# TensorE multiplies a constant tile with itself at eighteen waits of a decoder step

## The chip, the cores and the metric

The kernel runs on the eight cores of one Trainium2 chip, one program on each, with no exchange between them. The metric is the device time of the slowest core in microseconds.

## The reference

One inference step of a one-layer hybrid decoder, on 4 prompts of 2048 tokens and 128 samples of 8 tokens, with a model width of 2048:

```
h   = rms_norm(x);  proj = h @ w_in               # u, v, z, xBC, dt
v   = layer_norm(gelu(v));  gate = gelu(u) * (tril(W_s) v + b)      # in chunks of 128 tokens
xBC = silu(causal_conv(xBC));  dt = softplus(dt)
y   = ssd_scan(x, dt, a, B, C) + d * x            # chunks of 128, 32 heads of 64, state of 128
y   = group_rms_norm(y * silu(z))
x   = x + rms_norm([gate | y] @ w_out)
x   = x + rms_norm(conv_ffn(rms_norm(x)))         # up 2048 -> 2 x 5632, conv, gelu * u, down
```

The outputs are the two results and the states of the scan and of the convolutions.

## The kernel before

Each core takes a half of one prompt (after a light pass over the tokens ahead of it, of which only the scan's state is wanted) and 16 of the 128 samples. Activations lie transposed, features on the partitions and tokens in the free dimension. Matrix products are in bf16 with float32 sums in the eight PSUM banks; means over features are float32 products with a constant tile (`c2048`, `c512`), and `onesb` is a 128x128 bf16 tile of ones, set by VectorE at the very start (line 2157; TensorE's program starts when `init`, line 2160, is done).

The work is cut into sixteen stages, in this order: `n1`, `L1`, `L2` (first norm and the light pass), then for token group A and then B `x` (the projection for x, B, C, with `pe_dt` ahead of it), `z`, `s` (scan together with the v projection), `g` (gate) and `w` (output projection), then `up` for both, `dA` and `dB`. Every engine has its own program, written out by hand in that order; semaphores join them. An engine may run at most one stage ahead of the others (`stage_start`, line 348). Weights go through four slots of 1 MB, refilled by DMAs that GpSimd issues when TensorE has freed a slot.

The TensorE functions that matter here, with the wait at which the change does something:

- `pe_first` (line 515): norm mean of the first 256 tokens (`pe_norm`, product at line 425), then two half units of the projection (line 508) that wait for VectorE's normalised tile `hT` and the first weights.
- `pe_norm` (line 416): waits for the sum of squares (`nacc`) and for the reading of the mean before it (`nrs`).
- `pe_dt` (line 435): 64 or 80 products of 32 columns (line 442) into bank 5, ahead of the large products of `pe_xunit` (line 491).
- `pe_halo` (line 632) and `pe_halo_mean` (line 653), in `sA` alone: small products for the two tokens ahead of group A (lines 636 to 650, some with 2 columns), and a mean of 32 float32 passes with 2 columns (line 658).
- `pe_ssd` (line 673): 16 steps in A, 20 in B. A step is `front` (transposes at line 706, segment sums at lines 718 to 721, `Rp` at line 732, `yo` at line 738), `diagonal` (line 750), `state` (line 764), `mean` (line 774) and one unit of the v projection (`pe_vunit`, line 670). `mean` of a step comes two steps later, so at the end of the stage the last one stands alone and waits for VectorE, GpSimd and ScalarE.
- `pe_gate` (line 801): u projection (line 847), the rows of the bias (line 821), and `spatial` (lines 833 to 837), whose first call waits for VectorE's `Q`. In B, products for the samples' decays (line 810) and states (line 882) come first or between.
- `pe_wout` (line 897, products at line 909); in B the first column chunk of four features, then `pe_sample_mean` (line 868), then the second chunk.
- `pe_chain_mean` (line 933, product at line 944): the mean for a normalisation over features, called between units of other work, as in `pe_up` (products at line 965).

A wait is a line of this form ahead of a product, and all that stands behind it on TensorE stands still too:

```python
            pe.wait_ge(aq.h, aq.of("sq", g, s))
            if s:
                pe.wait_ge(aq.h, aq.of("ln", "rst", g, s - 1))
            for b in range(4):
                o = pe.matmul(ps[:, 1, 0:128], c512[:, :], m["sq0"][:, b * 128:(b + 1) * 128], start=(b == 0), stop=(b == 3))
```

Of the kernel before, what the change touches and what calls it, by code (L numbers as in the profile page):

```python
# [104 lines left out]
def emit(nc, tables, strict):  # L105
# [296 lines left out]
    def pe_pair(pe, n0, two, *freed):  # L402
# [9 lines left out]
        return region[freed[1:]]  # L412

    NT = {"L1": ((3, 7), (8, 13)), "L2": ((1, 6), (7, 12))}

    def pe_norm(pe, g, p):
        w = PIECES[g][p][1]
        pe.wait_ge(dq.h, dq.of("nacc", g, p))
        if (g, p) != ("L1", 0):
            pe.wait_ge(aq.h, aq.of("ln", "nrs", *norm_before(g, p)))  # L420
        n = 8 if g == "L1" else 4
        for k in range(n):
            if k == 4:
                pe.wait_ge(aq.h, aq.of("nsq", g, p, 3))
            o = pe.matmul(ps[:, 4, 0:w], c2048[:, :], NQ(g, p)[:, k // 4, k % 4, 0:w], start=(k == 0), stop=(k == n - 1))
        o.then_inc(sx.h, sx.ev("nmean", g, p))
# [8 lines left out]
    def pe_dt(pe, g):  # L435
        h, t0 = H[g], TB[g]
        pe.wait_ge(dq.h, dq.of("hT", g, 1))
        if g == "L1":
            pe.wait_ge(wdt_in.h, wdt_in.of("wdt"))
        for i in range(NTILE[g]):  # L440
            for k in range(16):
                o = pe.matmul(ps[:, 5, i * 32:(i + 1) * 32], h[:, k, t0 + i * 128:t0 + (i + 1) * 128],
                              wdt[:, k * 32:(k + 1) * 32], start=(k == 0), stop=(k == 15))
        o.then_inc(sx.h, sx.ev("dt", g))
# [70 lines left out]
    def pe_first(pe):  # L515

        pe_norm(pe, "L1", 0)
        pe.wait_ge(dq.h, dq.of("hT", "L1", 0))
        early[0] = pe_w(pe)
# [111 lines left out]

    def pe_halo(pe):
        pe.wait_ge(dq.h, dq.of("rhs7"))
        pe.wait_ge(dq.h, dq.of("csT", "A"))
# [10 lines left out]
        for b in range(16):  # L645
            o = pe.matmul(ps[:, 4, 2 * b:2 * b + 2], Sb[:, b * 128:(b + 1) * 128], CT["A"][:, b // 4, 0:2])
        o.then_inc(sx.h, sx.ev("yo7"))
        pe.wait_ge(dq.h, dq.of("Lh7"))
        for h in range(32):
# [23 lines left out]
    def pe_ssd(pe, g):  # L673
# [3 lines left out]
        if g == "A":  # L677
            pe_halo(pe)
            pe.wait_ge(aq.h, aq.of("etot", g))
        else:  # L680
            pe.wait_ge(de.h, de.of("z", g, 15, 1))
            pe.wait_ge(aq.h, aq.of("rs", "x", "A"))
            pe.wait_ge(aq.h, aq.of("Ejx"))
# [14 lines left out]
        def front(s):  # L698
            i, q = s // 4, s % 4
            t0, kd = tcol(g, i), skind(g, i)  # L700
            if q == 0:
                pe.wait_ge(ae.h, ae.of("Bt", g, i))
            else:
# [38 lines left out]
        def diagonal(s):  # L742
            i, q = s // 4, s % 4
            pe.wait_ge(dq.h, dq.of("Lh", g, 2 * s + 1))
            if s:
# [21 lines left out]
        def mean(s):  # L767
            if skind(g, s // 4) == "s":
                return
            pe.wait_ge(aq.h, aq.of("sq", g, s))  # L770
            if s:
# [27 lines left out]
    def pe_gate(pe, g):  # L799
        t = GT[g]  # L800
        pe.wait_ge(de.h, de.of("D", g, 4 * SSDT[g] - 1))
        pe.wait_ge(de.h, de.of("Stadd", g, 15))
# [21 lines left out]
        def spatial(h):  # L824
            if h == 0:
                pe.wait_ge(de.h, de.of("Q", g, 15))
                pe.wait_ge(dq.h, dq.of("ws", g))
# [71 lines left out]
    def pe_wout(pe, g):  # L899
# [12 lines left out]
        if g == "B":  # L912
# [4 lines left out]
            for f in range(4):  # L917
                W.append(pe_w(pe))
                unit(f, 0, W[f])
            pe_sample_mean(pe)  # L920
            pe.wait_ge(dq.h, dq.of("yout", g, 19))
            for f in range(4):
# [10 lines left out]
    def pe_chain_mean(pe, g, which):  # L933

        if (which, g) == ("x", "A"):
            pe.wait_ge(po.h, po.of("accx", 15))
        else:
            pe.wait_ge(dq.h, dq.of("acc", which, g))
        acc = FI[g]["acc"] if which == "f" else CH[g]["acc"]
# [1846 lines left out]
```

## Time and profile before

| | |
|---|---|
| median of three runs | 2508.21 us (2506.29 to 2509.51) |
| the profiled execution | 2520.77 us |
| its span, slowest core (core 0) | 2519.2 us (eight cores: 2498.0 to 2519.2) |
| TensorE products, weight loads | 2301.6 us (91%), 1486.7 us (59%) |
| VectorE, ScalarE, GpSimd | 1360.8 us (54%), 866.3 us (34%), 681.6 us (27%) |
| mean granted TensorE clock, core 0 | 0.967 of full speed |
| chain that ended last | PE 72%, DVE 11%, issue 6%, DMA 5% |

Times in the profile are microseconds from the start of the span. PE is TensorE's products, PEld its weight loads, DVE VectorE, ACT ScalarE, POOL GpSimd. The granted clock is the share of full speed that TensorE was given; over a stretch it is a mean. Durations of products are modelled: in a row that merges several, the stretch from the first start to the last end is the better measure.

### The profile page before, as it was taken

The numbers are of one execution on the slowest core, as the hardware profiler recorded it, in microseconds if no ns is written. First come the engines' busy times: TensorE is split into PE (matmuls) and PEld (weight loads), VectorE is DVE, ScalarE is ACT, GpSimd is POOL, SyncE is SP. The second block draws the span as 40 slices with busy tenths as digits, with TensorE's granted clock in tenths as the row PEclk, the third lists the DMA queues.
The fourth block names the chain that finished last, engine by engine and source line by source line (L and its number), as shares of the span: only waits on it lengthen the run. The fifth ranks groups of instructions, "written<-read, shape, count | busy, mean of one in ns | idle before, by whom it ended". The sixth has DMA issues, their size and how long they took to land.

```text
span 2519.2 us, 44634 instructions; the slowest of 8 cores (2498.0 to 2519.2 us)
## 1 busy us (share of the span) xinstructions
PE 2301.6 (91%) x15886; PEld 1486.7 (59%) x15985; DVE 1360.8 (54%) x2729; ACT 866.3 (34%) x1590; POOL 681.6 (27%) x757
## 2 busy tenths in 40 slices
PE   4888999889998898877999999999999999999994
PEld 3467886557445565555667544555555675446763
DVE  3757434775234734875321485888888975000113
ACT  2655532552225633543121342333333332011110
POOL 1336522550002723641200230222221210010223
PEclk8999998999998999998999999999999999999997
DMA  8775687934986875856668998766655896987997
GB/s 194 151 159 111 124 161 132 116 95 132 185 159 125 190 138 97 126 126 203 151 119 172 174 192 159 163 159 160 159 142 134 179 177 127 172 153 125 182 178 156
DMA packets 83338, 381.55 MB, mean 151 GB/s; under 512 B 9904, under 2 KB 18352, under 8 KB 58032
## 3 DMA queue, kind: packets, MB, share of 16 engines
q0 software_dynamic: 43952, 283.27, 62.2%
q1 hardware_dynamic: 34560, 78.63, 11.8%
q10 hardware_dynamic: 4608, 16.78, 1.7%
q8 instruction: 132, 2.16, 0.4%
q14 instruction: 86, 0.70, 0.1%
HBM read 576.88 MB, written 59.85 MB: 253 GB/s over the span
## 4 chain that ended last, share of the span: by engine, by line
PE 72%; DVE 11%; issue 6%; DMA 5%; ACT 3%; POOL 1%; DVEq 0%; SPq 0%; POOLq 0%; ACTq 0%
PE psum L965 23%; PE psum L988 10%; PE psum L909 10%; PE psum L491 7%; PE psum L847 5%; PE psum L623 5%; PE psum L670 4%; DMA t_wslot<-w_down 1%; DMA t_x1r<-x_A 1%; DVE t_caccb L1639 1%; DMA x_B<-t_mo 1%; DVE t_mix L1836 1%; PE psum L1008 1%; DVE t_hL L1594 1%; DVE t_fa L2041 1%
## 5 line engine op out<-in xcount | busy, mean ns | idle before, releaser
L965 PE MATMUL psum<-t_h,t_wslot 128*128 128x512 bf16 (+2 forms) x4209 | 699.1, 327 | 6.8 <-DVE t_h L2011 3.2
L965 PEld LDWEIGHTS psum<-t_h,t_wslot 128*128 128x128 bf16 x4224 | 410.8, 97 | 295.0 <-issue 10.1
L988 PE MATMUL psum<-t_actT,t_wslot 128*128 128x321 bf16 (+1 forms) x1936 | 328.0, 332 | 10.0 <-DMA t_wslot<-w_down 8.3
L1480 ACT ACTIVATE t_fa<-psum,t_cpk 128x510 f32<-128x510 f32 (+2 forms) x264 | 175.5, 670 | 432.3 <-PE psum L965 321.3
L988 PEld LDWEIGHTS psum<-t_actT,t_wslot 128*128 128x128 bf16 x1936 | 189.9, 98 | 148.4 <-issue 15.8
L909 PE MATMUL psum<-t_mix,t_wslot 128*128 128x321 bf16 (+1 forms) x1525 | 258.8, 332 | 5.8 <-ACT t_accw L1429 3.1
L909 PEld LDWEIGHTS psum<-t_mix,t_wslot 128*128 128x128 bf16 x1536 | 152.2, 99 | 111.1 <-issue 7.8
L2108 DVE TENSOR_TENSOR t_accf<-t_accf,t_sqf 128x510 f32<-128x510 f32 (+2 forms) x32 | 23.7, 739 | 330.6 <-ACT t_sqf L1508 330.6
L2041 DVE SCALAR_TENSOR_TENSOR t_fa<-psum,t_cpk,t_fa 128x510 f32<-128x510 f32 (+2 forms) x264 | 150.3, 569 | 88.3 <-ACT t_fa L1480 87.4
L2228 POOL TENSOR_TENSOR t_cacc<-t_cacc,t_caccb 128x512 f32<-128x512 f32 (+2 forms) x88 | 116.9, 1330 | 223.9 <-DVE t_caccb L1639 145.4
L2052 DVE SCALAR_TENSOR_TENSOR t_fa<-psum,t_cpk,t_fa 128x510 f32<-128x510 f32 (+2 forms) x264 | 150.4, 570 | 19.7 <-DVE t_fa L2041 1.8
L2218 POOL DMA_DIRECT2D t_wslot<-w_up x62 | 34.8, 561 | 439.3 <-PE psum L965 398.1
L1639 DVE SCALAR_TENSOR_TENSOR t_cacc<-psum,t_cpk,t_cacc 128x512 f32<-128x512 f32 (+2 forms) x88 | 65.8, 748 | 138.3 <-ACT t_caccb L1170 71.9
L1504 ACT COPY t_fo<-psum 128x321 f32<-128x321 f32 (+1 forms) x48 | 23.0, 479 | 325.3 <-PE psum L988 296.6
L491 PE MATMUL psum<-t_hL,t_wslot 128*128 128x258 bf16 (+2 forms) x888 | 134.1, 308 | 0.6 <-issue 0.2
L491 PE MATMUL psum<-t_hB,t_wslot 128*128 128x322 bf16 (+1 forms) x768 | 113.0, 307 | 15.2 <-DVE t_cacc L1647 15.2
L2218 POOL DMA_DIRECT2D t_wslot<-w_down x64 | 34.1, 533 | 296.3 <-PE psum L988 251.7
L1165 ACT ACTIVATE t_cacc<-psum,t_cpk 128x512 f32<-128x512 f32 (+2 forms) x88 | 70.9, 805 | 114.2 <-PE psum L491 104.2
L491 PEld LDWEIGHTS psum<-t_hL,t_wslot 128*128 128x128 bf16 x896 | 87.2, 100 | 36.1 <-issue 0.8
L491 PEld LDWEIGHTS psum<-t_hB,t_wslot 128*128 128x128 bf16 x768 | 75.0, 99 | 53.4 <-issue 21.5
L491 PE MATMUL psum<-t_hA,t_wslot 128*128 128x259 bf16 (+1 forms) x768 | 87.3, 274 | 4.6 <-DVE t_caccb L1639 4.6
L1971 DVE TENSOR_TENSOR t_accw<-t_accw,t_sqw 128x512 f32<-128x512 f32 (+1 forms) x30 | 22.8, 759 | 123.1 <-ACT t_sqw L1429 123.0
(313 smaller groups left out, 3603.1 us busy)
## 6 DMA issues: line engine op xcount, KB each, us to landing
t_wslot<-w_up POOLq DMA_DIRECT2D x62, 1024.0 KB, 11.3
t_wslot<-w_in POOLq DMA_DIRECT2D x60, 1024.0 KB, 9.7
t_wslot<-w_down POOLq DMA_DIRECT2D x64, 704.0 KB, 8.3
t_wslot<-w_out POOLq DMA_DIRECT2D x32, 1024.0 KB, 11.9
t_wslot<-w_v POOLq DMA_DIRECT2D x16, 1024.0 KB, 10.3
t_wslot<-w_ub POOLq DMA_DIRECT2D x16, 1024.0 KB, 6.6
t_sj<-sstT POOLq DMA_DIRECT2D x32, 512.0 KB, 10.5
o_sst_s<-t_sj ACTq DMA_DIRECT2D x32, 512.0 KB, 6.6
```

The lines of the kernel that those rows point to most:

```text
L491: o = pe.matmul(psf[:, r0:r0 + n], W[:, (half * 16 + k) * 128:(half * 16 + k + 1) * 128], H[g][:, k, c0:c0 + n], start=(k == 0), stop=(k = ...
L623: o = pe.matmul(bk[:, 0:n], W[:, kk * 128:(kk + 1) * 128], H[g][:, k, c0:c0 + n], start=(k == 0), stop=(k == 15))
L670: o = pe.matmul(bk, h[:, k, c0:c0 + 128], W[:, (k % 8) * 512:(k % 8 + 1) * 512], start=(k == 0), stop=(k == 15))
L847: o = pe.matmul(bk[:, 0:n], W[:, kk * 128:(kk + 1) * 128], H[g][:, k, c0:c0 + n], start=(k == 0), stop=(k == 15))
L909: o = pe.matmul(bk[:, 0:n], W[:, k * 128:(k + 1) * 128], mix[g][:, k, c0:c0 + n], start=(i == 0), stop=(i == 31))
L965: o = pe.matmul(bk[:, 0:n], W[:, kk * 128:(kk + 1) * 128], h[:, k, c0:c0 + n], start=(k == 0), stop=(k == 15))
L988: o = pe.matmul(bk[ck][:, 0:n], W[:, k * 128:(k + 1) * 128], actT[g][:, kk, c0:c0 + n], start=(kk == 0), stop=(kk == 43))
L1480: a.activation(fa[q][z][:, o0:o0 + w], pb("fconv", g, c, z, ck)[:, 2:2 + w], AF.Identity, bias=fcw[:, ch, 3:4], scale=fcw[:, ch, 2:3]).the ...
L1639: o = v.scalar_tensor_tensor(out, src, w(3 - d), out, MUL, ADD)
L2041: v.scalar_tensor_tensor(out, bk[:, 1:1 + npr], w(1), out, MUL, ADD).then_inc(dq.h, dq.ev())
L2052: o = v.scalar_tensor_tensor(out, bk[:, 0:npr], w(0), out, MUL, ADD)
L2228: pl.tensor_tensor(cacc[u % 3][:, o:npr], cacc[u % 3][:, o:npr], caccb[g][u % 2][:, o:npr], ADD).then_inc(po.h, po.ev("conv", g, c))
```

## The change

A new helper, `pe_warm(pe, bank, n)`, issues `n` products of the tile of ones with itself, read four times over to make 512 columns, into the whole of a PSUM bank. Nobody reads them; the next product into that bank overwrites them. It is called ahead of waits, 223 products in 18 calls as the program runs. Some waits are moved ahead of a call, so that the bank's last reader is done. No other product, and nothing on another engine, is changed.

```diff
+    def pe_warm(pe, bank, n):
+        for _ in range(n):
+            pe.matmul(ps[:, bank, :], onesb[:, :], mk(onesb[:, :], [(0, 4), (1, 128)]), start=True, stop=True)
...
     def pe_norm(pe, g, p):
         w = PIECES[g][p][1]
-        pe.wait_ge(dq.h, dq.of("nacc", g, p))
         if (g, p) != ("L1", 0):
             pe.wait_ge(aq.h, aq.of("ln", "nrs", *norm_before(g, p)))
+        if (g, p) == ("L2", 0):
+            pe_warm(pe, 4, 7)
+        pe.wait_ge(dq.h, dq.of("nacc", g, p))
...
     def pe_dt(pe, g):
+        if g in BEHIND:
+            pe.wait_ge(aq.h, aq.of("etot", BEHIND[g]))
+        pe_warm(pe, 5, {"L1": 0, "L2": 6, "A": 8, "B": 15}[g])
         pe.wait_ge(dq.h, dq.of("hT", g, 1))
...
     def pe_first(pe):
+        pe_warm(pe, 7, 36)
         pe_norm(pe, "L1", 0)
+        pe_warm(pe, 7, 30)
         pe.wait_ge(dq.h, dq.of("hT", "L1", 0))
...
     def pe_halo(pe):
+        pe.wait_ge(aq.h, aq.of("etot", "A"))
+        pe_warm(pe, 5, 7)
         pe.wait_ge(dq.h, dq.of("rhs7"))
...
         o.then_inc(sx.h, sx.ev("yo7"))
+        pe_warm(pe, 5, 6)
         pe.wait_ge(dq.h, dq.of("Lh7"))
...
         if g == "A":
             pe_halo(pe)
-            pe.wait_ge(aq.h, aq.of("etot", g))
         else:
+            pe_warm(pe, 5, 6)
             pe.wait_ge(de.h, de.of("z", g, 15, 1))
...
             if q == 0:
+                if (g, i) == ("B", 0):
+                    pe_warm(pe, 7, 10)
                 pe.wait_ge(ae.h, ae.of("Bt", g, i))
...
         def diagonal(s):
+            if s >= 18:
+                pe_warm(pe, 7, 7)
             pe.wait_ge(dq.h, dq.of("Lh", g, 2 * s + 1))
...
         def mean(s):
+            if s == 15:
+                pe.wait_ge(de.h, de.of("yo", g, 15))
+                pe_warm(pe, 7, 28 if g == "A" else 16)
             pe.wait_ge(aq.h, aq.of("sq", g, s))
...
     def pe_gate(pe, g):
+        if g == "B":
+            pe_warm(pe, 7, 5)
         pe.wait_ge(de.h, de.of("D", g, 4 * SSDT[g] - 1))
...
         def spatial(h):
             if h == 0:
+                if g == "A":
+                    pe_warm(pe, 6, 7)
                 pe.wait_ge(de.h, de.of("Q", g, 15))
...
             pe_sample_mean(pe)
+            pe_warm(pe, 6, 12)
             pe.wait_ge(dq.h, dq.of("yout", g, 19))
...
         else:
+            if (which, g) == ("x", "B"):
+                pe.wait_ge(aq.h, aq.of("rs", "m", g))
+                pe_warm(pe, 6, 10)
             pe.wait_ge(dq.h, dq.of("acc", which, g))
```

## Rows read from the trace of the kernel before

**Rows 1.** The head of the page: span, and TensorE's busy time and share.

```profile
span 2519.2 us, 44634 instructions; the slowest of 8 cores (2498.0 to 2519.2 us)
PE 2301.6 (91%) x15886; PEld 1486.7 (59%) x15985; DVE 1360.8 (54%) x2729; ACT 866.3 (34%) x1590; POOL 681.6 (27%) x757
```

**Rows 2.** Stretches: busy time (x count), then clock; the sum is over all 23 at half.

```profile
402.00:419.50 17.50, 15.43 (x104) 12.42 (x106) 3.92 (x14) 5.70 (x14) 3.28 (x4) 0.51 0.70 132
...
1129.00:1132.50 3.50, 3.50 (x23) 2.34 (x22) 3.50 (x11) 0.60 (x1) 0.00 (x0) 0.52 0.02 9
...
sum 148.00, PE 117.61 PEld 74.72 DVE 56.43 ACT 41.24 POOL 35.58; mean PE 5.11 PEld 3.25 DVE 2.45 ACT 1.79 POOL 1.55
...
1575.00:2120.00 545.00, 542.67 (x3471) 339.08 (x3501) 459.93 (x1093) 180.74 (x284) 121.80 (x115) 1.00 0.70 155
```

**Rows 3.** Timeline of TensorE (start, length, idle before): 512 columns at either clock.

```profile
68.27 3.62 PE L491 MATMUL psum<-t_hL,t_wslot 128*128 128x512 bf16 x16
...
972.61 0.63 PE L720 MATMUL psum<-t_nsel,t_csT 128*128 128x512 bf16 x1
973.04 0.63 PE L721 MATMUL psum<-t_Mnbp,t_identb 128*128 128x512 bf16 x1
```

**Rows 4.** Timeline of TensorE and, last, of ScalarE in the first stage.

```profile
14.31 6.42 PE L425 MATMUL psum<-t_nq,t_c 128*128 128x256 f32 x16 [14.31 <-DVE t_nq L1583]
29.97 5.36 PE L508 MATMUL psum<-t_hL,t_wslot 128*128 128x256 bf16 x32 [9.24 <-DMA t_wslot<-w_in]
35.16 3.62 PE L425 MATMUL psum<-t_nq,t_c 128*128 128x256 f32 x16
...
20.27 1.06 ACT L1091 ACTIVATE t_nq<-t_xst 128x1024 f32<-128x1024 f32 x1 [0.46 <-DMA t_xst<-xl]
```

**Rows 5.** Timeline of TensorE, core 0 in `L1`, `L2`, `xA`; last core 1 in `L1`.

```profile
81.97 1.97 PE L425 MATMUL psum<-t_nq,t_c 128*128 128x256 f32 x8 [2.02 <-ACT t_xsl L1202]
...
140.04 1.75 PE L442 MATMUL psum<-t_wdt,t_hL 128*128 128x32 bf16 x64 [1.66 <-DVE t_hL L1594]
...
244.86 1.88 PE L442 MATMUL psum<-t_wdt,t_hA 128*128 128x32 bf16 x64 [2.13 <-POOL t_h L2252]
...
79.81 2.89 PE L425 MATMUL psum<-t_nq,t_c 128*128 128x256 f32 x8 [2.02 <-ACT t_xsl L1202]
```

**Rows 6.** Timeline of TensorE in the halo of `sA`.

```profile
403.03 0.99 PE L650 MATMUL psum<-t_Lh,t_xdt 128*128 128x2 bf16 x32 [1.76 <-DVE t_Lh L1740]
...
406.96 6.82 PE L658 MATMUL psum<-t_t,t_c 128*128 128x2 f32 x32
```

**Rows 7.** Timeline of TensorE at the end of `sA` and in `gA`; last VectorE.

```profile
566.07 2.05 PE L774 MATMUL psum<-t_sq,t_c 128*128 128x128 f32 x8 [6.76 <-ACT t_rst L1109]
569.12 9.01 PE L847 MATMUL psum<-t_hA,t_wslot 128*128 128x257 bf16 x64 [1.00 <-ACTq L356]
...
583.14 0.59 PE L833 MATMUL psum<-t_wsTp,t_gv 128*128 128x128 bf16 x4 [2.00 <-DVE t_Q L1900]
...
578.46 4.22 DVE L1900 SCALAR_TENSOR_TENSOR t_Q<-psum,t_cpk,t_Q 128x128 f32<-128x128 f32 x16 [1.14 <-PE psum L821]
```

**Rows 8.** Timeline of TensorE in `xB`, `sB`, `gB`, `wB` and `up`.

```profile
761.62 2.30 PE L442 MATMUL psum<-t_wdt,t_hB 128*128 128x32 bf16 x80 [3.77 <-DVEq L356]
...
971.95 0.43 PE L706 MATMUL psum<-t_identb,t_xs 128*128 128x128 bf16 x4 [2.65 <-ACT t_Bt L1331]
...
1128.26 1.22 PE L774 MATMUL psum<-t_sq,t_c 128*128 128x128 f32 x8 [4.02 <-ACT t_rst L1109]
...
1139.22 0.87 PE L750 MATMUL psum<-t_Lh,t_xdtp 128*128 128x128 bf16 x8 [2.29 <-DVE t_ysS L1819]
...
1153.83 0.57 PE L882 MATMUL psum<-t_CT,t_sjb 128*128 128x8 bf16 x16 [4.19 <-DMA t_sjb<-sstb]
...
1273.45 16.77 PE L909 MATMUL psum<-t_mix,t_wslot 128*128 128x321 bf16 x100 [3.08 <-ACT t_accw L1429]
...
1507.61 2.06 PE L944 MATMUL psum<-t_accw,t_c 128*128 128x321 f32 x4 [2.73 <-DVE t_accw L1990]
```

## The prediction

> **What bounds the kernel now.** I began with the head of the page [rows 1]: TensorE is busy for 2301.6 of 2519.2 us, so this kernel is TensorE's program with short holes in it, and a microsecond taken out of that program is worth about a microsecond as long as nothing else sets the pace just there. The profiled execution took 2520.8 us (2519.2 of span and 1.6 around it); the three runs have a median of 2508.2. I work out a saving in the execution and take it off the median.
>
> Then the table of stretches by clock [rows 2]. The granted clock has two levels here, 1.00 and 0.50 (2.4 and 1.2 GHz). The long dense stretch from 1575 to 2120 us runs wholly at 1.00. I scanned the span in half-microsecond steps: outside the idle end there are 23 stretches at 0.50, together 148 us with their edges, and TensorE is busy in 117.6 us of them. That is the purse: at most half of it, 59 us, could ever be saved. Every stretch begins during or just after a hole or a run of very small products. What a product costs on each level is in [rows 3]: sixteen 512-column products in 3.62 us, 0.22 us each at full clock; two of them start 0.43 us apart at half.
>
> Last the order of TensorE's work at each place where the diff adds products [rows 4 to 8], for the length of the hole, what ends it, and the level behind it. I compared these holes on all eight cores: within 0.05 us they are nearly all the same, but the clock behind them isn't: core 0 waits 2.02 us at 81.97 and goes on at 1.00 (8 products in 1.97 us), core 1 waits the same 2.02 us and needs 2.89 us for them [rows 5].
>
> **The change, part by part.** It adds 223 products of 512 columns (18 fills), about 49 us of TensorE at 0.22 us, and removes nothing. They all stand in TensorE's own queue, so a fill costs nothing only while the hole behind it is longer. Fill against hole: 7 in 2.02, 6 in 1.66, 8 in 2.13 [rows 5]; 6 in 1.76 [rows 6]; 28 in 6.76, 7 in 2.00 [rows 7]; 15 in 3.77, 10 in 2.65, 16 in 4.02, 7 in 2.29, 12 in 3.08, 10 in 2.73 [rows 8]. The tightest are 28 in 6.76 and 15 in 3.77: they fit if a product takes less than 0.241 and 0.251 us. At 0.22 all fit. The fills that I have no row for (7 at the halo, 7 in the first diagonal, 6 at the start of the B scan, 5 at the B gate) are of the same proportions. The moved waits cost nothing: the decay exponentials and the 15th `yo` eviction are done microseconds before, hidden behind whole units of products; no DMA and no queue but TensorE's is touched.
>
> Where a fill spares a half-clock stretch, I count half of the large products in it, and ask who is late next:
> - First stage [rows 4]. The 36 products run before 14.31, from the memset of the ones on (about 2 us), so even at 0.43 us (15.4 us) they end near 17.5. Sixteen products at 14.31 take 6.42 us and the same sixteen at 35.16 take 3.62, so the first mean may end 2.8 us earlier; worth nothing, since ScalarE still has two squares ahead of its reading, the first at 20.27 behind a DMA. The 30 then fill 6.6 us of a wait that ends with a weight DMA at 29.97; 2.6 to 5.5 us stay empty, and [rows 6] and [rows 8] have the clock at half behind holes of 2 to 3 us. Bounds 0 and 1.7 (half of 3.4 us of cold products); I take 0.5.
> - L2 norm, L2 dt: core 0 is at full clock behind both, 0. On a core like 1 up to 2. I take 0 for core 0.
> - A dt [rows 5]: the 64 small products hardly care (1.88 against 1.75 us); behind them 2.3 us of large ones at half clock: 1.2.
> - Halo [rows 2, 6]: 17.5 us at half, the largest stretch. But its middle is 6.82 us of products with 2 columns, and no row shows such a run at full clock behind a fill. If the clock holds through it, it takes about half (3.3) and the products around it save 4.3: 7.6. If it falls again as soon as they start, only what lies between is saved, and ScalarE's evictions pace that. 1.0, nearer the lower end, because the clock did not rise once during those 6.82 us; range 0 to 7.6.
> - Mean of step 15 and gate A [rows 7]: the mean takes 2.05 us at half clock (1.0 saved), the 64 products of 257 columns behind it 9.01, where 64 halves of 0.22 are 7.1 (1.9). VectorE is the next one late: its row at 578.46 had waited 1.14 for TensorE, so of the 2.9 only 1.0 + 1.1 go through: 2.1. First spatial product of A: 32 products of 257 columns behind it at half, 1.6.
> - B dt [rows 8]: 3.6 us of large products at half: 1.8.
> - Start of the B scan: from 971.95 to 975.5 all at half: 1.7.
> - Tail of the B scan [rows 2, 8]: VectorE is busy 3.50 of 3.50 us at 1129, so it sets the pace, 0.7 (0 to 1.8). Gate B: nothing; TensorE stands 4.19 us at 1153.83 for a DMA that starts when VectorE ends the scan, and arrives no earlier.
> - Output projection B: 6.1 us of products behind 1273.45 at half: 3.0. The x mean of B: 2.06 us at half clock, on the way to VectorE's normalisation: 1.0; what TensorE saves beyond it is taken back by its later wait for that.
>
> Sum: 0.5 + 1.2 + 1.0 + 2.1 + 1.6 + 1.8 + 1.7 + 0.7 + 3.0 + 1.0 = 14.6 us. The execution would take 2506.2, the median 2493.6.
>
> A rule speaks against so much. By the rows the cold stretches cost up to 59 us, 2.3% of the span [rows 1, 2]. The Trainium skill (TensorE: Matmul & The Clock Gate, Part 1) says that the ramp's penalty is under 1% of a typical kernel's span and is not to be fitted, as it varies from run to run. By it the whole purse would be 25 us and my share of it, a quarter, 6.3 (2502, inside the range). The trace holds more than the rule allows; cores 0 and 1 at the L2 norm bear out its second half.
>
> **Rivals.**
> A, *a fill outlasts its hole* (slower). Place: all 18 fills, above all 28 in 6.76 us. If the fills ran at 0.43 us, the overruns would be 5.2 there, 2.6 at B dt, 2.8 at the B mean, 3.5 at the 30 (which would end at 33.5), 2.0 and 1.5 at the last two and about 11 elsewhere: 28.6, so 2537. It decides from 0.25 to 0.29 us a product. For it: single-value data and an unchanged stationary tile say nothing about how the chip's clock counts them. Against: each fill starts behind dense work at full clock, except the first. 0.04.
> E, *the constant products don't hold the clock* (the change doesn't do what it says). The clock falls at the same instants as before. Core 0's falls some 3.2 us into the hole of 6.76; 13 of 28 products would be slow, an overrun of 2.1; with the 30 of the first stage 3.6 in all: 2508 to 2512. Against: nothing in the rows sets one product apart from another of its size, and behind dense work all of them run at full clock [rows 3]. 0.06.
> B, *the cold stretches move*. Each later product starts at another moment, and [rows 5] show that the same hole costs one core 2 us and another nothing. Four new ones at 1.7 on the slowest core give back 6.8: 2500. 0.13.
> C, *another engine takes it*. Only dt A, dt B, projection B and the spatial product are paced by TensorE alone: 1.2 + 1.8 + 3.0 + 1.6 = 7.6, so 2501. For it: VectorE's row at 1129. 0.09.
> D, *the halo stays warm too*, with the first stage and the L2 norm at their upper bounds: 14.6 + 6.6 + 1.2 + 2 = 24.4, so 2484. 0.08.
>
> **How the numbers follow.** The forecast has 0.60, its own range is 2489 to 2498. About 0.2% (5.0 us) is what a measurement of this kernel can tell from none, so faster begins below 2503.2. The forecast, B, C and D hold 0.90 and lie there, less 0.02 for a B or C worse than priced: 0.88. E and that 0.02 lie within the bound, 0.08; A is 0.04. The range takes in B and C and most of D: 2485 to 2503.
>
> **What would show it.** The stretches at 0.50 behind 566, 583, 761, 972, 1129, 1139 and 1273 are gone, those at 57, 156, 480, 641, 808, 1153, 1241, 1542 and 2142 remain; the mean clock rises from 0.967 to about 0.98; the mean of step 15 takes some 1.0 us instead of 2.05; fills step by 0.22 us and a hole is left behind each; the 2-column run of the halo takes either 6.8 or about 3.5 us. I am wrong if TensorE goes from a fill into its product without a hole, if the clock falls inside fills, or if the mean clock rises and the span does not follow.

## The result, and the profile after

The change is faster by 0.4%: the ratio of the kernel after to the kernel before, run on the same chip, is 0.9963 [0.9950, 0.9975], and in a second timing 0.9958 [0.9944, 0.9973]. On the 2508.2 us of before that is 2499 us and 2498 us, a saving of 9 to 11 us where I forecast 14.6 (2493.6). The stated range (2485 to 2503) held it and the sign was right; a third of the sum is missing.

The head of the page of the kernel after:

```profile
span 2510.5 us, 45184 instructions; the slowest of 8 cores (2490.2 to 2510.5 us)
...
PE 2366.6 (94%) x16208; PEld 1511.8 (60%) x16208; DVE 1367.9 (54%) x2729; ACT 867.2 (35%) x1590; POOL 681.6 (27%) x757
```

TensorE is busy for 65 us more than before [rows 1], of which 49 are the fills. But this page shows core 5, and the spans and mean clocks of the cores, which I read next, say that it is not a core to compare with:

```profile
core 0: 2496.3 us, clock 0.979
...
core 4: 2508.2 us, clock 0.962
core 5: 2510.5 us, clock 0.963
```

In this execution cores 4 and 5 ran at 0.81 of full clock from 9 to 266 us, which the second timing's profile does not have and kernels without a fill can have (experiment 3), so below I compare the other six cores and all eight of the second profile. Their mean clock is 0.975 to 0.986, against 0.965 to 0.969 before: the "about 0.98" that I forecast.

Core 0 of the kernel after, the products of TensorE in order (line 417 is the fill; start, duration, count, and in brackets the hole ahead with what ended it):

```profile
2.57 9.97 PE L417 MATMUL psum<-t_onesb 128*128 128x512 bf16 x36 [2.57 <-DVE t_csT L2190]
...
16.00 6.64 PE L417 MATMUL psum<-t_onesb 128*128 128x512 bf16 x30
...
27.30 5.26 PE L518 MATMUL psum<-t_hL,t_wslot 128*128 128x256 bf16 x32 [4.66 <-DMA t_wslot<-w_in]
...
232.94 0.22 PE L571 MATMUL psum<-t_xdl,t_BtL 128*128 128x128 bf16 x1
...
235.28 3.47 PE L417 MATMUL psum<-t_onesb 128*128 128x512 bf16 x8 [2.13 <-POOL t_h L2282]
238.55 1.81 PE L452 MATMUL psum<-t_wdt,t_hA 128*128 128x32 bf16 x64
...
400.47 6.83 PE L673 MATMUL psum<-t_t,t_c 128*128 128x2 f32 x32
...
552.76 6.21 PE L417 MATMUL psum<-t_onesb 128*128 128x512 bf16 x28
559.70 1.13 PE L796 MATMUL psum<-t_sq,t_c 128*128 128x128 f32 x8 [0.73 <-ACT t_rst L1139]
561.83 7.23 PE L873 MATMUL psum<-t_hA,t_wslot 128*128 128x257 bf16 x64 [1.00 <-ACTq L356]
...
570.37 0.61 PE L845 MATMUL psum<-t_wsTp,t_onesb 128*128 128x128 bf16 x8 [1.31 <-DMA t_Q<-bsp]
572.14 0.38 PE L845 MATMUL psum<-t_wsTp,t_onesb 128*128 128x128 bf16 x4 [1.16 <-DVE t_Q L1930]
...
573.42 3.19 PE L417 MATMUL psum<-t_onesb 128*128 128x512 bf16 x7
576.41 0.56 PE L859 MATMUL psum<-t_wsTp,t_gv 128*128 128x128 bf16 x4
...
748.52 3.40 PE L417 MATMUL psum<-t_onesb 128*128 128x512 bf16 x15 [0.47 <-issue]
751.82 2.15 PE L452 MATMUL psum<-t_wdt,t_hB 128*128 128x32 bf16 x80
```

The same on core 3, at the gate:

```profile
568.47 0.61 PE L845 MATMUL psum<-t_wsTp,t_onesb 128*128 128x128 bf16 x8
571.01 0.38 PE L845 MATMUL psum<-t_wsTp,t_onesb 128*128 128x128 bf16 x4 [1.94 <-DVE t_Q L1930]
...
572.27 1.67 PE L417 MATMUL psum<-t_onesb 128*128 128x512 bf16 x7
574.47 0.38 PE L859 MATMUL psum<-t_wsTp,t_gv 128*128 128x128 bf16 x4 [0.53 <-DVE t_Q L1930]
```

Read four things here. Ahead of the mean of step 15 all is as forecast: 28 products in 6.21 us, a hole of 0.73 left, the mean in 1.13 us where [rows 7] have 2.05, the 64 gate products in 7.23 where they had 9.01. At 235.28 it is not: the hole of 2.13 us is still there *ahead* of the eight fill products, they take 3.47 us, and the dt products start right behind them. At 573.42 on core 0 seven products take 3.19 us, 0.43 apiece, behind three holes (1.31, 1.16 and 0.65 of VectorE); on core 3, where the first of them is absent, they take 1.67. And the halo's 32 small products take 6.83 us, as before [rows 6].

To see where the time went I set twenty landmarks (first products of the stages and of the steps in question) and took the mean of each stretch over the cores. The spread between two profiles of one kernel is some 0.5 us per stretch, in a few 1.5. "Before" is the mean of the kernel before and of the one with the waits alone (first experiment), "after" that of the two profiles of the change.

| from | to | before | after | difference |
|---|---|---|---|---|
| L1's norm for L2 | L2 dt | 59.2 | 58.4 | -0.8 |
| L2 dt | A dt | 102.2 | 103.5 | +1.3 |
| A dt | halo | 155.7 | 155.1 | -0.6 |
| halo | mean of step 15, A | 165.0 | 164.9 | -0.1 |
| mean of step 15, A | u products | 2.9 | 2.1 | -0.9 |
| u products | first spatial, A | 14.2 | 14.1 | -0.1 |
| first spatial, A | projection, A | 57.5 | 56.2 | -1.3 |
| projection, A | B dt | 120.9 | 119.4 | -1.6 |
| B dt | B scan | 209.7 | 207.4 | -2.3 |
| B scan | B `Rp` of the samples | 171.9 | 170.8 | -1.1 |
| B `Rp` | samples' mean, B | 118.0 | 118.9 | +0.9 |
| samples' mean, B | `up` | 137.5 | 134.8 | -2.7 |
| `up` | x mean, B | 107.5 | 107.5 | 0 |

Together with the stretch ahead of these, from the dt of L1 on (-0.1), that is -9.5 us. A fill that overruns lengthens the stretch that ends at its place; what it spares lies in the next.

The clock did what I forecast, and the time did not follow all the way. In the same profiles TensorE's busy time at half clock is 109 us a core before and 62 after. If all of that were on the path, half of the difference, 23 us, would be saved; 9 to 11 came. Between B dt and the B scan, for one, 7.8 us at half clock are gone, for 2.3 us of time; between the B scan and `Rp` 7.0, for 1.1.

### The profile page after: what moved, and what is told of

The parts are those of the page before. It is cut to its first block, busy times and chain, and to the rows that moved or that the text cites. A ratio compares the mean times of both kernels' runs of the same rounds, so it can differ in the third digit from the quotient of the medians.

```text
span 2510.5 us, 45184 instructions; the slowest of 8 cores (2490.2 to 2510.5 us)
## 1 busy us (share of the span) xinstructions
PE 2366.6 (94%) x16208; PEld 1511.8 (60%) x16208; DVE 1367.9 (54%) x2729; ACT 867.2 (35%) x1590; POOL 681.6 (27%) x757
## 4 chain that ended last, share of the span: by engine, by line
PE 74%; DVE 9%; issue 7%; DMA 5%; ACT 3%; POOL 1%; SPq 0%; DVEq 0%; POOLq 0%; ACTq 0%
PE psum L995 23%; PE psum L935 10%; PE psum L1018 10%; PE psum L501 9%; PE psum L635 5%; PE psum L873 5%; PE psum L685 4%; DMA t_wslot<-w_down 1%; DMA t_x1r<-x_A 1%; DMA t_xst<-xl 1%; DVE t_mix L1866 1%; DMA x_B<-t_mo 1%; PE psum L1038 1%; DVE t_cacc L1677 1%; DVE t_fa L2071 1%
## 5 line engine op out<-in xcount | busy, mean ns | idle before, releaser
L995 PE MATMUL psum<-t_h,t_wslot 128*128 128x324 bf16 (+2 forms) x4224 | 697.8, 326 | 5.3 <-DVE t_h L2041 3.3
L501 PE MATMUL psum<-t_hL,t_wslot 128*128 128x258 bf16 (+2 forms) x896 | 159.1, 345 | 0.0
L501 PEld LDWEIGHTS psum<-t_hL,t_wslot 128*128 128x128 bf16 x896 | 96.0, 109 | 49.5 <-issue 34.7
```

The costliest lines, as they stand in the source:

```text
L501: o = pe.matmul(psf[:, r0:r0 + n], W[:, (half * 16 + k) * 128:(half * 16 + k + 1) * 128], H[g][:, k, c0:c0 + n], start=(k == 0), stop=(k = ...
L995: o = pe.matmul(bk[:, 0:n], W[:, kk * 128:(kk + 1) * 128], h[:, k, c0:c0 + n], start=(k == 0), stop=(k == 15))
```

## The experiments

All kernels compute the whole of the reference. Ratios are to the kernel before, on the same chip.

**1. The waits alone.** All fills are empty, the moved waits stay.

```diff
-        for _ in range(n):
+        for _ in range(0):
```

> All waits stand where the change put them, but no product is added. If the added products make the change's gain (my theory), this kernel takes the time of the one before within 0.2%, and its mean clock is 0.966 to 0.969 as before. If the moved waits did it, it is faster by about 0.4%, as the change. If the moved waits cost, it is slower, and the products are worth more than the change's 9 us.

Measured: 0.9995 [0.9984, 1.0007]; mean clock 0.967 to 0.974, a little above the 0.966 to 0.969 expected. Moving the waits is worth nothing that the interval can show (4 us at most), so the effect is the fills'.

**2. The A dt fill ahead of its wait.** The hole at 235 is ended by GpSimd's `t_h` copy; that wait stands in `pe_xmain`, one line ahead of the call of `pe_dt`, and so ahead of the fill.

```diff
     def pe_dt(pe, g):
...
         pe_warm(pe, 5, {"L1": 0, "L2": 6, "A": 8, "B": 15}[g])
+        if g == "A":
+            pe.wait_ge(po.h, po.of("hA"))
...
     def pe_xmain(pe, g):
-        if g == "A":
-            pe.wait_ge(po.h, po.of("hA"))
         pe_dt(pe, g)
```

> The 8 products of the A dt now stand ahead of the wait for GpSimd's copy of the halo (2.13 us) instead of behind it. Theory 1: in the change they overran by their whole length, 1.7 us at full and up to 3.5 us at half clock, since that wait stands ahead of pe_dt. Then this kernel is faster than the change by 1.7 to 4 us (ratio to before 0.9947 to 0.9957 where the change had 0.9963), the fill begins within 0.3 us of the last product of L2, and the large products behind the dt run at full clock. Theory 2, the missing half of the gain is cold stretches that only moved: the ratio stays at 0.996, and a stretch at half clock turns up behind the next hole (about 276 us) whatever is done here.

Measured: 0.9946 [0.9928, 0.9965]. The same place on core 4 of this kernel:

```profile
242.42 0.22 PE L573 MATMUL psum<-t_xdl,t_BtL 128*128 128x128 bf16 x1
...
243.21 1.89 PE L417 MATMUL psum<-t_onesb 128*128 128x512 bf16 x8 [0.57 <-ACT t_caccb L1200]
244.93 1.76 PE L454 MATMUL psum<-t_wdt,t_hA 128*128 128x32 bf16 x64
```

From the product before the hole to the first dt product is 2.51 us, and the fill runs at full clock. In experiment 3, which has the fill where the change has it, it is 5.4 us (core 5):

```profile
239.99 0.22 PE L569 MATMUL psum<-t_xdl,t_BtL 128*128 128x128 bf16 x1
...
242.28 3.23 PE L417 MATMUL psum<-t_onesb 128*128 128x512 bf16 x8 [2.07 <-POOL t_h L2280]
245.35 1.75 PE L452 MATMUL psum<-t_wdt,t_hA 128*128 128x32 bf16 x64
```

And in experiment 4, which has no fill there, 2.46 us (core 1):

```profile
241.51 0.22 PE L567 MATMUL psum<-t_xdl,t_BtL 128*128 128x128 bf16 x1
...
243.97 1.88 PE L450 MATMUL psum<-t_wdt,t_hA 128*128 128x32 bf16 x64 [2.24 <-POOL t_h L2273]
```

So the fill as the change has it costs 2.9 us at the place, and ahead of the wait 0.05. On all eight cores of experiment 2 this distance is 2.51 us; on the undisturbed cores of the change it is 4.0 to 5.7. The interval of the whole kernel (0.9946 against 0.9963 and 0.9958) overlaps those of the change; it is the rows that show it. The gain behind the fill is smaller than I had counted even so: no product there is at half clock any more, but from A dt to the halo it is 155.4 us, where before has 155.7.

**3. No fills in the first stage.**

```diff
-        pe_warm(pe, 7, 36)
         pe_norm(pe, "L1", 0)
-        pe_warm(pe, 7, 30)
```

> The change without the 36 and 30 products of the first stage. Forecast in the prediction: they are worth 0.5 us (0 to 1.7), so this kernel takes the change's time or up to 0.07% more. Rival: dense products on all cores from 2.5 us on are what brought the 0.81 clock on cores 4 and 5 of the change's profile from 9 to 266 us (13 us of span); then without them no run has a pair of cores at 0.962 mean clock, and the median is lower than the change's by 1 to 3 us.

Measured: 0.9957 [0.9944, 0.9969], no worse than the change. In it TensorE is busy for 3.9 us at reduced clock between 20 and 38 us, with the fills 3.8, before 4.1 (means of the cores). The 30 products end at 22.64 and the weights come at 27.30; in the 4.66 us between, the clock falls again. 66 of the 223 products are for nothing. As for the rival in the expectation: none of these six executions has a pair of cores at a low clock, but one of experiment 1, which adds no product at all, has (0.953 and 0.954 on cores 6 and 7, 0.968 to 0.971 on cores 0 to 3). So the dense start is not needed for it.

**4. Seven fills** (88 products): the mean of step 15 and the first spatial product of A, B dt, the two at the start of the B scan, projection B and its x mean. The others are deleted, as

```diff
-        if s >= 18:
-            pe_warm(pe, 7, 7)
```

> Only 88 of the 223 products in the seven fills to which the prediction gave most: 28 at the mean of step 15 of A, 7 at A's first spatial product, 15 at B's dt, 6 and 10 at the start of B's scan, 12 in B's output projection, 10 at B's x mean. The prediction's terms for them sum to 11.2 us. By the trace of the change the spatial fill fell into half clock and the gate's gain stopped at a DMA of the bias, so I expect 2.1 -> 1.2 and 1.6 -> 0.8, in all about 9 us: ratio 0.9960 to 0.9968, as good as or better than the change, since the A dt fill is left out (+1.7 to 3.3) and so are gains of about 2 us at the L2 norm on cores like core 1. If all fills carry alike, it has 88/223 of the change's gain, 0.9985.

Measured: 0.9968 [0.9952, 0.9983]. At the end of the B scan (136 to 178 us behind its first transpose) TensorE is busy for 8.8 us at half clock, as before (8.4), against 1.3 and 0 in the two profiles of the change; at 80 to 100 us the cold stretch is back. Yet the time differs from the change by no more than the intervals allow. The table's stretches say why: against the change 1.9 us are won ahead of A dt, where the overrun is gone, and 0.9 are lost at the L2 norm, 0.6 behind A dt and 1.1 in the B scan. VectorE paces TensorE at the end of that scan ([rows 2], 1129), so the half clock there costs no more.

**5. Fills where the profile of the change still shows half clock.** Experiments 2 and 3, and new fills: 12 products ahead of unit 8 of B's projection for x, B and C, 14 ahead of the light pass's transposes, one behind each of the first 15 products of the halo mean (two passes each), and some ahead of the gates' rows and first and last spatial products.

```diff
                               start=(b == 0), stop=(b == 3))
+                if (gq, b) != (3, 3):
+                    pe_warm(pe, 5, 1)
...
+            if g == "B" and u == 8:
+                pe_warm(pe, 4, 12)
...
+                    pe_warm(pe, 6 if g == "A" else 7, 4 if r == 2 else 2)
```

> The version that the first four runs point to: the change without the 66 products of the first stage, the A dt fill ahead of its wait, and seven new fills (14 ahead of the first transpose of L1, 12 at the 9th unit of B's x projection, 1 between each two of the halo mean's 16 products, 4 and 2 between the bias rows in A and B, 7 at B's first spatial product, 5 at the last spatial product of A and B). Theory 1 (what counts is whether a fill starts in the hole and TensorE is next late): half-clock products fall from 62 to 68 us (the two best so far) to about 45 a core, the halo mean takes about 5 instead of 6.8 us and the products behind it run at full clock (2.6 us saved), the spatial product of A comes 1 us earlier; in all 4 to 8 us faster than the A dt variant's 0.9946, so 0.9915 to 0.9935. Theory 2 (cold stretches only move): the halo segment gains, the others give back what they gain, 0.994 to 0.995. A fill that overran would show in the segment table as 0.2 to 2.6 us.

Measured: 0.9924 [0.9903, 0.9945], faster than the change (0.9958 [0.9944, 0.9973] beside it), with mean clocks of 0.983 to 0.988:

```profile
span 2487.5 us, 45192 instructions; the slowest of 8 cores (2476.1 to 2487.5 us)
```

TensorE's busy time at reduced clock, mean per core: 113.5 us before, 61.2 in the second profile of the change, 38.0 here. The halo mean is now decided by the clock at which it starts. Core 0:

```profile
401.06 0.28 PE L675 MATMUL psum<-t_t,t_c 128*128 128x2 f32 x2
401.20 0.38 PE L417 MATMUL psum<-t_onesb 128*128 128x512 bf16 x1
...
406.36 0.28 PE L675 MATMUL psum<-t_t,t_c 128*128 128x2 f32 x2
407.06 0.38 PE L739 MATMUL psum<-t_csT,t_selc 128*128 128x128 bf16 x4 [0.42 <-ACT t_rs L1145]
```

Core 2:

```profile
399.51 0.42 PE L675 MATMUL psum<-t_t,t_c 128*128 128x2 f32 x2
399.79 0.59 PE L417 MATMUL psum<-t_onesb 128*128 128x512 bf16 x1
...
409.50 0.42 PE L675 MATMUL psum<-t_t,t_c 128*128 128x2 f32 x2
410.35 0.58 PE L739 MATMUL psum<-t_csT,t_selc 128*128 128x128 bf16 x4 [0.42 <-ACT t_rs L1145]
```

With 15 large products in between, core 0 needs 5.6 us where the small ones alone took 6.8, and goes on at full clock (4 products in 0.38). Core 2 started at half, stayed there, and needs 10.4. Core 5 is like core 2 and cores 4 and 7 like core 0; on cores 1, 3 and 6 the clock fell just ahead of the run and rose again inside it (6.4 to 6.6 us).

**6. The fill ahead of the mean of step 15 doubled**, to measure what a product costs once the cover is gone.

```diff
-                pe_warm(pe, 7, 28 if g == "A" else 16)
+                pe_warm(pe, 7, 56 if g == "A" else 16)
```

> 56 products instead of 28 ahead of the mean of step 15 of A. The hole holds 6.76 us, 56 products at 0.216 us take 12.1. If a product costs its full-clock time and nothing hides an overrun (the prediction's rival A, priced by itself), the mean of step 15 starts 5.3 us later than in the change, that is 7.7 + 5.4 = about 13 us behind the step before it, and the rest of the program follows at the same distances. If ones-products took more than 0.216 us each, it is more; if the queue let the mean pass them, nothing.

Measured: one execution of 2504.2 us, no interval. Core 0:

```profile
548.51 12.25 PE L417 MATMUL psum<-t_onesb 128*128 128x512 bf16 x56
560.60 1.05 PE L796 MATMUL psum<-t_sq,t_c 128*128 128x128 f32 x8
```

From the first fill product to the mean is 12.09 us, in the change 559.70 - 552.76 = 6.94. The 28 products add 5.15 us and the hole is gone, so a product costs 12.09 / 56 = 0.216 us. The 28 of the change leave 0.73 us of their hole free. The x mean of B comes 4.9 us later than in the change (1496.9 against 1492.0 us, means of the cores), so nothing behind hides such an overrun.

**7. Narrow products**: twice as many, but of 2 columns.

```diff
-        for _ in range(n):
-            pe.matmul(ps[:, bank, :], onesb[:, :], mk(onesb[:, :], [(0, 4), (1, 128)]), start=True, stop=True)
+        for _ in range(2 * n):
+            pe.matmul(ps[:, bank, 0:2], onesb[:, :], onesb[:, 0:2], start=True, stop=True)
```

> The same fills at the same places with twice as many products, each of 2 columns instead of 512. If it is the streamed columns that hold the clock, the clock falls as in the kernel before at the mean of step 15 of A, B's dt, the start of B's scan and B's output projection (mean clock 0.966 to 0.97, 105 to 114 us of half-clock products a core), and the A dt costs only 0.5 us more. If a TensorE that is merely issuing products and loading weights is enough, mean clock is 0.98 as in the change.

Measured: one execution of 2507.3 us, mean clocks 0.969 to 0.971, TensorE busy at half clock for 103 us a core (95 to 112; 113 before). Core 0:

```profile
553.59 1.54 PE L417 MATMUL psum<-t_onesb 128*128 128x2 bf16 x56
560.52 2.05 PE L796 MATMUL psum<-t_sq,t_c 128*128 128x128 f32 x8 [5.39 <-ACT t_rst L1139]
...
563.57 9.66 PE L873 MATMUL psum<-t_hA,t_wslot 128*128 128x257 bf16 x64 [0.99 <-ACTq L356]
```

56 narrow products fill only 1.54 us of the hole; the mean takes its 2.05 us as without any fill, and the gate 9.66 where before has 9.01 [rows 7]. So the narrow fills do not do the wide ones' work. This does not separate width from time, as they were both short and narrow. At A dt they cost 0.3 us.

**8. The change once more**, on the chip of experiments 5 to 7.

> The change as it is, on the same chip and beside the same runs of before as the kernel with more fills. 0.9955 to 0.9970 if the first measurement holds. Its profile also tells whether cores at 0.81 from 9 to 266 us belong to it (then a pair of cores shows it again) or were a disturbance.

Measured: 0.9958 [0.9944, 0.9973], slowest core 2495.3 us, with none at 0.81 for long. The first timing was no outlier.

**9. One step further**: experiment 5, with three fill products ahead of the halo mean's step (`front(0)` of A), and 3 or 7 ahead of the fifth unit of the v projection, where VectorE's `t_raw` leaves holes of some 2 us in both scans; with the kernel of experiment 5 beside it.

```diff
+                elif (g, i) == ("A", 0):
+                    pe_warm(pe, 5, 3)
...
             if vt is not None and q == 3:
+                pe.wait_ge(de.h, de.of("yo", g, s))
+                pe_warm(pe, 7, 3 if (g, i) == ("A", 3) else 7)
                 pe_vunit(pe, g, vt, 4, Wa, Wb)
```

> The kernel with more fills, and eleven more: 3 products ahead of the first x transpose of A's scan (its hole of 0.81 us; on core 2 the clock had fallen there, and the filled halo mean then took 10.4 us instead of the 5.6 of core 0), and 7 (3 in the last of A) ahead of the fifth v unit of each of the eight tiles, whose hole is 2.1 us. Theory 1: on all eight cores the halo mean takes 5.4 to 5.8 us, so the segment from the halo mean to the mean of step 15 and the B scan shrink by some 4 and 2 us: 3 to 6 us faster than the kernel with more fills (0.9924 to 0.990). Theory 2, only moved: within 1 us of it. If a fill ahead of the fifth v unit delays the raw eviction's user, B's segment grows by up to 0.2 us a tile.

> The kernel with more fills once more, beside the same runs of before: 0.990 to 0.9945 if the first measurement holds.

On this chip the kernel before itself took 2589 us (median), as cores 4 to 7 were at a low clock throughout, so no ratio of the whole chip can be formed. Cores 0 to 3 were undisturbed in some executions. Their slowest took 2511.2 us before (mean of 6 executions), 2486.7 with the further step (5), and 2486.3 and 2495.6 in the only two of experiment 5's kernel, too few to tell the two apart. I ran both again on another chip.

> Once more, since in the first timing the kernel before itself took 2589 us on that chip and its clock lay at 0.94. As there: theory 1, 0.990 to 0.9924, 3 to 6 us faster than the kernel with more fills, and the halo mean at 5.4 to 5.8 us on all eight cores; theory 2, within 1 us of it.

> The kernel with more fills beside it, same chip, same runs of before: 0.990 to 0.9945.

Here cores 4 to 7 were at a low clock in all kernels, the kernel before too (median 2664 us), so again no ratio of the whole chip. Cores 0 to 3 (die 0) were undisturbed in most executions, with clocks of 0.965 and more before and 0.982 and more with fills. Their slowest took 2510.6 us before (mean of 10 executions), 2491.5 in experiment 5's kernel (8) and 2484.0 with the further step (6). That is 0.9924 of before, as in experiment 5, and 0.9894; the further step wins 7.5 us, give or take 3, at or above the upper end of the 3 to 6 expected. Theory 2 is excluded. In the profile of the further step:

```profile
die 0 (median of its cores): 2478.9 us, clock 0.988
```

The kernel of experiment 5 beside it:

```profile
die 0 (median of its cores): 2490.8 us, clock 0.986
```

The x mean of B starts at 1477.6 us in the one and at 1481.7 in the other (mean of four cores), so 4 us are won by then; the rest of the 12 between the medians of these two profiles comes behind it, 2.5 us up to the down projection and 5 in it, which the edit does not touch. The halo mean's 32 passes (first and last start), core 0 of the further step:

```profile
L675 PE MATMUL psum<-t_t,t_c x32: 165/210/251, 397.6 to 402.9; 128*128 128x2 f32 x32
```

and core 2 of the kernel of experiment 5:

```profile
L675 PE MATMUL psum<-t_t,t_c x32: 165/232/354, 401.2 to 407.4; 128*128 128x2 f32 x32
```

With the three products ahead it is 5.3 us between these starts on all eight cores (5.6 to the end of the last pass, inside the 5.4 to 5.8 expected); without them 5.3 on four cores, 6.2 and 6.1 on two, and 10.1 on two.

## Why the prediction was right or wrong

**Right.** TensorE sets the time, stretches behind holes run at half clock, constant products behind dense work hold it up, and part of that comes through. The mean clock came out as forecast. By terms, forecast against measured:

- Mean of step 15: 1.0 forecast, 0.9 measured. B dt and what follows: 1.8, and 2.3 measured. That they agree is in part luck: in the same stretch lies the one at 808 us, at which no fill stands and which lost 3 us at half clock as well. Projection B: 3.0, and 2.7 measured behind the samples' mean; but the stretch ahead of that, from `Rp` on, is 0.9 us longer than before. Experiment 5 has it 3.6 us shorter than before, so it is open to the clock; which cold stretch moved in there I did not settle.
- The moved waits: 0 forecast, 0.9995 measured.
- Rival A's price of 0.43 us a product held for two fills, E is excluded (28 in 6.21), D did not occur, as the halo's 2-column run took 6.8 us on 15 of the 16 core profiles.
- Of my signs of being wrong, two showed: the clock fell inside fills (A dt, first spatial product of A), and TensorE went from a fill into its product without a hole there and at five stage starts (L2 dt, halo, B dt, B scan, B gate). At those five the overrun is 0 to 0.4 us: the fill begins 0.47 to 0.73 us after the hole does.

**Wrong: A dt, 1.2 saved.** The step that failed is the comparison "8 in 2.13": I set the count against the length of the hole and did not ask on which side of the fill the hole's wait stands. It stands in the caller, ahead of `pe_dt`. The fill began when the hole was over and the clock was down or about to fall, and cost 1.6 to 3.2 us, 2.9 on the cores shown (experiments 2 to 4). Over the stretches +1.3 and -0.6 remain, instead of -1.2. This is the largest miss, 1.9 us. And the 1.2 itself was too much: with the fill ahead of its wait, 0.3 came (experiment 2), which is inside the spread.

**Mis-sized: halo, 1.0.** 0.1 came (165.0 and 164.9). The two fills take some 2 us at half clock out of it, but the clock has fallen again when the 2-column run starts, which is 6.5 us behind the first halo product instead of 6.8. The upper part of the range was open all the same: with fills inside the run experiment 5 has 163.4, and experiment 9, with one ahead of it and others further on in the scan, 160.2.

**Half right: what caps the gate of A, of whose 1.9 I let 1.1 through.** The 64 gate products take 1.8 us less. VectorE's `t_Q`, which I named, then makes TensorE wait 1.94 us instead of 1.16 on core 3, as worked out. But in 8 of the 16 core profiles of the change another is later still: the bias' DMA into `t_Q`, 1.31 to 1.75 us with 1.16 for VectorE behind it. [Rows 7] do not show that transfer, because the gate then gave it time, and I did not ask for it. In experiment 6, which starts the gate 5 us later, TensorE waits for the DMA on one core of eight (0.83 us) and for VectorE alone, 1.6 to 1.7 us, on the others. From the first gate product to the first spatial one core 0 of before takes 14.02 us and core 3 of after 13.37: where both covers hold, 0.65 comes through.

**Mis-sized: the first spatial product of A, 1.6.** The holes of the bias rows (1.94 and 0.65 us on core 3) lie just ahead of its fill. In 13 of the 16 core profiles the clock fell in them or inside the fill, which took 2.5 to 3.2 us for a hole of 2.00 [rows 7], and 1.67 in the other three. The overrun of up to 1.2 us eats what the gate saved (14.2 before, 14.1 after as means), and 1.3 are won behind it. That is rival A at one place.

**Mis-sized: first stage, 0.5.** Nothing that experiment 3 can show: half clock is as long without these fills. The lower bound was the better value, and the rows that I quoted for it, half clock behind holes of 2 to 3 us, said so.

**Mis-sized: start and tail of the B scan, 1.7 + 0.7.** 1.1 at most came, with the gate's start in it. The clock is full where the fills stand, and 7.0 us at half clock are gone in this stretch, most of them for no time. So something other than TensorE sets the pace over more of this stretch than its tail; what, these runs do not settle. Further on, between 8 and 136 us behind the scan's first transpose, TensorE is busy at half clock for some 4 us (3.4 and 4.7 in the two profiles of the change, 3.4 and 3.0 before), behind `t_raw` holes that are in neither kernel filled. Experiment 9 fills them; there it is 0, and the stretch takes 168.4 us instead of 170.8.

**Left out: gains elsewhere.** The L2 norm, which I set to 0 by core 0, gives 0.8 as a mean of the cores; and 1.6 came between projection A and B dt, where no fill stands, because the stretch at 641 us is gone (3.4 us at half clock on every core of before, 0 in the change). That is rival B in both directions: a program that starts a little earlier meets the same holes with another outcome. Of the nine cold stretches that I said would remain, that at 641 vanished and that at 808 mostly, and core 0 has new ones, of which the windows show the first two (span, TensorE's busy time, then the other engines'; the clock is third from the end):

```profile
276.00:279.50 3.50, 3.50 (x21) 2.48 (x19) 0.82 (x2) 0.63 (x1) 2.70 (x3) 0.55 0.34 28
...
989.00:993.00 4.00, 3.48 (x9) 1.27 (x10) 0.97 (x2) 0.62 (x1) 2.30 (x2) 0.60 0.00 0
```

**The x mean, 1.0: not resolved.** The mean itself takes 1.3 us on every core instead of 1.5 to 1.8, and from it to the first product of the down projection it is 608.5 us instead of 610.7, but the cores of one profile differ there by up to 7. It lies in the last 1000 us, which vary too much. In the profile of before these take 997 us on core 7 and 1017 on core 3, with one and the same program. Core 3, the down projection of before (count, busy time, mean, idle ahead):

```profile
L988 PE MATMUL psum<-t_actT,t_wslot 128*128 128x321 bf16 (+1 forms) x1936 | 326.1, 331 | 12.6 <-DMA t_wslot<-w_down 10.9 <-issue 0.9 <-DVE t_fa L2052 0.8
L1008 PE MATMUL psum<-t_actT,t_wslot 128*128 128x321 bf16 x176 | 26.6, 315 | 7.3 <-DMA t_wslot<-w_down 7.3
```

Core 6 of the change's second profile, the fastest core of all its eight:

```profile
L1018 PE MATMUL psum<-t_actT,t_wslot 128*128 128x321 bf16 (+1 forms) x1883 | 311.0, 327 | 3.3 <-DMA t_wslot<-w_down 2.3 <-issue 0.9
L1038 PE MATMUL psum<-t_actT,t_wslot 128*128 128x321 bf16 x176 | 26.3, 313 | 4.2 <-DMA t_wslot<-w_down 4.1
```

The waits for the last weights are 18 us on the one and 6 on the other. That part of the time follows the transfers, and it decides which core is the slowest. So the 9.5 us of the table are a mean over cores up to 1500 us; that they agree with the measured 9 to 11 us is in part luck.

**The page's rule.** By the rule that the ramp costs under 1% of the span and varies from run to run (The Trainium skill, TensorE: Matmul & The Clock Gate, Part 1) I had worked out 6.3 us; the runs have 9 to 11, between it and my sum. The first half does not hold here: experiment 5 takes 0.76% out and still has 38 us of TensorE at reduced clock, and experiment 9's further step has 1.06% out on the four cores that can be compared. The second half does, even between the cores of one execution: the halo mean of experiment 5 starts at full clock on core 0 and at half on core 2.

## What to carry to other kernels

A filler must stand ahead of the wait that makes the hole, in program order: look up which instruction the hole's wait belongs to, callers included, before you compare its length with the hole. Count it at the reduced rate where another hole lies just ahead of it (7 products in 3.19 us here, not 1.67), and leave it out where as long a wait follows it as here in the first stage (4.7 us). What it makes of the clock is not yet time: ask who is late next at each place, as here less than half of what the clock gave back arrived. Then take a new profile, since every fill moves all that follows and the cold stretches with it; here a second round doubled the gain of the first.

## What the runs showed of the hardware

- The granted clock had a third level: 0.81 on cores 4 and 5 alone, from 9 to 266 us, in the first profile of the change, and on cores 6 and 7 from 2356 us to 2469 and 2482. A window of core 5:

```profile
100.00:150.00 50.00, 49.42 (x310) 25.61 (x309) 40.29 (x65) 26.25 (x47) 15.35 (x15) 0.81 0.81 148
```

  Core 6 had 1.00 in the same 50 us. The Trainium skill (TensorE: Matmul & The Clock Gate, Part 1) describes a limiter at 13/16 that takes the whole die. The level agrees (the record has 0.8125). The reach varies: here it is two cores of a die, in the last profiles of experiment 9 all four of die 1, where cores 4 and 5 have it at the same times to 1 us, and cores 6 and 7 at others. One execution of the kernel before has a mean clock of 0.81 to 0.82 on cores 4 to 7. What sets it off I don't know.
- The halo mean's run of 32 float32 passes with 2 columns takes 6.8 us where the clock is at half when it starts, as on all cores of the kernel before, and 3.6 where it is at full throughout. That needs no fill inside it: experiment 2, core 0:

```profile
404.31 3.63 PE L673 MATMUL psum<-t_t,t_c 128*128 128x2 f32 x32
408.36 0.51 PE L735 MATMUL psum<-t_csT,t_selc 128*128 128x128 bf16 x4 [0.42 <-ACT t_rs L1139]
```

  On core 3 of that run it is 3.6 too, and on one core of experiment 1 it is 3.7. But without fills inside, the clock never lasted beyond it: in the twelve core profiles in which it was at full at the start of the run or 0.2 us later, it fell inside the run or within 1 us of its end (3.6 to 5.5 us). With one 512-column product behind every second pass the run takes 5.6 us from full, and the clock stayed there; from half it took 6.4 to 6.6 where the clock rose inside it and 10.4 where it did not.
- At the end of a stage TensorE stands 0.47 to 0.73 us with no other engine to wait for, as the 0.47 at 748.52, ahead of the fill. A hole of 3.77 us has 3.3 for filling.
